# Hybrid decoder step: the rotation of q and k moved from a matmul per projection tile to packed rows

## The diff under test

The matmul with `rot` and the arithmetic after it go. ScalarE copies q and k from PSUM straight into one array `qk` of 128 x 1600 floats (two copies for each tile of q). When k is copied, ScalarE issues six transfers that bring the 2 x 16 turning rows, each 1600 long, into a packed array of 128 x 400: once in order, once with the halves of each pair exchanged. VectorE turns them with three operations behind step 4 of the scan (after the gate of step 3), and ScalarE issues two transfers that bring the rows back into `qk`. TensorE's transposes of k (`ktok`) and the scores behind them wait for these; `ktok` now stands behind za2 and za3, and ScalarE's gates for these two stand behind the issue of the transfers back. Buffers of the old form are laid out anew, and the ring of five PSUM banks loses the five rotation jobs.

```diff
 
-C_ID, C_ROT, C_COS, C_SIN = 0, 128, 256, 576
-C_MP, C_MS, C_SEL, C_END = 896, 1152, 1536, 1664
+ROW = 400
+C_ID, C_COS, C_SIN = 0, 128, 128 + ROW
+C_MP, C_MS, C_SEL, C_END = 928, 1184, 1568, 1696
 
...
     ang = pos[None, :] * inv[:, None]
-    c[:, C_COS:C_COS + TOK] = 1.0
-    for kv in range(KV):
-        a = kv * HD
-        for d in range(half):
-            c[a + d, C_COS:C_COS + TOK] = c[a + d + half, C_COS:C_COS + TOK] = np.cos(ang[d])
-            c[a + d, C_SIN:C_SIN + TOK] = -np.sin(ang[d])
-            c[a + d + half, C_SIN:C_SIN + TOK] = np.sin(ang[d])
-            c[a + d + half, C_ROT + a + d] = c[a + d, C_ROT + a + d + half] = 1.0
+    for p in range(P):
+        h, d, piece = p // 32 % 2, p // 4 % half, p % 4
+        tok = np.concatenate([np.tile(np.arange(SEQ), NQ),
+                              (SEQ + T * np.arange(NB)[:, None, None] + np.arange(T) + 0 * np.arange(NQ)[:, None]).ravel(),
+                              np.arange(TOK)])[piece * ROW:(piece + 1) * ROW]
+        c[p, C_COS:C_COS + ROW] = np.cos(ang[d, tok])
+        c[p, C_SIN:C_SIN + ROW] = np.sin(ang[d, tok]) * (1.0 if h else -1.0)
...
         ident = const[:, C_ID:C_ID + P]
-        rot = const[:, C_ROT:C_ROT + P]
-        cos, sin = const[:, C_COS:C_COS + TOK], const[:, C_SIN:C_SIN + TOK]
+        cos, sin = const[:, C_COS:C_COS + ROW], const[:, C_SIN:C_SIN + ROW]
...
         h_lo = sb("h_lo", [P, KT, TOK], F32R)
-        hn = sb("hn", [P, 2, TOK])
-        hf = sb("hf", [P, 2, TOK])
+        hh = sb("hh", [P, 4 * P + 2 * ROW])
+        hn = hh[:, 0:2 * TOK].rearrange("p (n t) -> p n t", n=2)
...
         pt = sb("pt", [P, 2, 4 * GC * T])
-        qT = sb("qT", [P, NQ, SEQ])
-        qs = sb("qs", [P, NB, NQ, T])
-        kT = sb("kT", [P, TOK])
-        qraw, rt = hn, hf
+        qk = sb("qk", [P, (NQ + 1) * TOK])
+        qT = qk[:, 0:NQ * SEQ].rearrange("p (i n) -> p i n", i=NQ)
+        qs = qk[:, NQ * SEQ:NQ * TOK].rearrange("p (b i t) -> p b i t", b=NB, i=NQ)
+        kT = qk[:, NQ * TOK:]
+        vraw = hn[:, 0, :]
+        pairs = hh[:, 4 * P:].rearrange("p (n x) -> p n x", n=2)
...
             return h_ready, l * (KT + 2) + k + 2 + k // 4
+
+        def rope_rows(v, d, n):
+
+            return qk[v * HD + d:v * HD + d + n, :]
+
+        def pair_rows(n, v, d, count):
+
+            p = v * 64 + 4 * d
+            return pairs[p:p + 4 * count, n, :]
 
...
         H_ready, fin_ready = sem("H_ready"), sem("fin_ready")
+        rope_in, rope_done, rope_back = sem("rope_in"), sem("rope_done"), sem("rope_back")
         gate_tanh = sem("gate_tanh")
...
 
-            def rope(l, n):
-                job = f"rope{n}"
-                if (l, n) == (0, 0):
-                    pe.wait_ge(rest_in, 16)
-                pe.wait_ge(*work.room(l, job))
-                pe.wait_ge(*proj.taken(l, f"q{n}" if n < 4 else "k"))
-                mm(work.bank(l, job)[:, 0:TOK], rot, qraw[:, n % 2, :], True, True).then_inc(work.filled(l, job), 1)
-
             def turn_B(l, n):
...
                 for n, rows in enumerate((P, P, NS)):
-                    ins = nc.tensor.transpose(b[0:rows, n * P:(n + 1) * P], qraw[:, 1, n * P:n * P + rows], ident)
+                    ins = nc.tensor.transpose(b[0:rows, n * P:(n + 1) * P], vraw[:, n * P:n * P + rows], ident)
                 ins.then_inc(work.filled(l, "vT"), 1)
...
                     modulations(l, f"q{m}")
-                    if m:
-                        rope(l, m - 1)
                     for n in TURNED_AFTER[l].get(f"q{m}", ()):
...
 
-                rope(l, 3)
                 project(l, "k")
...
                 project(l, "v")
-                rope(l, 4)
                 values(l)
...
 
+                for m in range(2, 4):
+                    project(l, f"za{m}")
+                    modulations(l, f"za{m}")
+
                 pe.wait_ge(*work.room(l, "ktok"))
-                pe.wait_ge(*work.taken(l, "rope4"))
+                pe.wait_ge(rope_back, (l + 1) * 32)
                 b = work.bank(l, "ktok")
...
                 nc.tensor.transpose(b[0:NS, P:2 * P], kT[:, SEQ:TOK], ident).then_inc(work.filled(l, "ktok"), 1)
-
-                for m in range(2, 4):
-                    project(l, f"za{m}")
-                    modulations(l, f"za{m}")
 
...
                     act.wait_ge(*proj.ready(l, job))
-                    if n >= 2:
-                        act.wait_ge(*work.taken(l, f"rope{n - 2}"))
-                    fn(qraw[:, n % 2, :], proj.bank(l, job)[:, 0:TOK], ACT.Copy).then_inc(proj.emptied(l, job), 1)
+                    src = proj.bank(l, job)[:, 0:TOK]
+                    if n < 4:
+                        step.add(fn(qT[:, n, :], src[:, 0:SEQ], ACT.Copy))
+                    fn(qs[:, :, n, :] if n < 4 else kT if job == "k" else vraw,
+                       src[:, SEQ:].rearrange("p (b t) -> p b t", b=NB) if n < 4 else src,
+                       ACT.Copy).then_inc(proj.emptied(l, job), 1)
 
...
                 hi_part(l, 10)
+                for m in range(4):
+                    act.wait_ge(*proj.taken(l, f"q{m}"))
+                act.wait_ge(*proj.taken(l, "k"))
+                step.wait()
+                for v in range(KV):
+                    act.dma_start(pair_rows(0, v, 0, 16), rope_rows(v, 0, 16)).then_inc(rope_in, 16)
+                    for h in range(2):
+                        act.dma_start(pair_rows(1, v, 8 * h, 8), rope_rows(v, 8 - 8 * h, 8)).then_inc(rope_in, 16)
                 if l:
...
                                               Ksb[h * GC:(h + 1) * GC, :, 0:P - s * GC]).then_inc(skew_in, 16)
+                act.wait_ge(rope_done, l + 1)
+                for v in range(KV):
+                    act.dma_start(rope_rows(v, 0, 16), pair_rows(0, v, 0, 16)).then_inc(rope_back, 16)
+
+                for m in range(2, 4):
+                    gate(m, f"za{m}")
+                    hi_part(l, 12 + m)
+                    if m == 3:
+                        modulation_rows(l, 4)
                 act.wait_ge(*work.ready(l, "ktok"))
...
 
-                for m in range(2, 4):
-                    gate(m, f"za{m}")
-                    hi_part(l, 12 + m)
-                    if m == 3:
-                        modulation_rows(l, 4)
                 def exponentials(g, heads=range(KV)):
...
 
-                def rope(n):
-
-                    job = f"rope{n}"
-                    if n:
-                        dve.wait_ge(*work.taken(l, f"rope{n - 1}"))
-                    dve.wait_ge(*proj.taken(l, f"q{n}" if n < 4 else "k"))
-                    step.add(tt(rt[:, 0, :], qraw[:, n % 2, :], cos, ALU.mult))
-                    dve.wait_ge(*work.ready(l, job))
-                    own(tt(rt[:, 1, :], work.bank(l, job)[:, 0:TOK], sin, ALU.mult))
-                    if n < 4:
-                        step.add(tt(qT[:, n, :], rt[:, 0, 0:SEQ], rt[:, 1, 0:SEQ], ALU.add))
-                        tt(qs[:, :, n, :], samples(rt[:, 0, :]), samples(rt[:, 1, :]), ALU.add)\
-                            .then_inc(work.emptied(l, job), 1)
-                    else:
-                        tt(kT[:, :], rt[:, 0, :], rt[:, 1, :], ALU.add).then_inc(work.emptied(l, job), 1)
+                def rope():
+
+                    dve.wait_ge(rope_in, (l + 1) * 96)
+                    step.add(tt(pairs[:, 0, :], pairs[:, 0, :], cos, ALU.mult))
+                    own(tt(pairs[:, 1, :], pairs[:, 1, :], sin, ALU.mult))
+                    tt(pairs[:, 0, :], pairs[:, 0, :], pairs[:, 1, :], ALU.add).then_inc(rope_done, 1)
 
...
                             "p (r b i) -> p r i b", r=2, b=NB)).then_inc(work.emptied(l, "h0"), 1)
-                    rope(m)
                     if l and m == 0:
...
                     carriers(0, 1)
-                    rope(3)
                     carriers(0, 2)
...
                 if l:
-                    rope(3)
                     lo_part(l, 10)
...
                         lo_part(l, 11)
-                        rope(4)
+                    if k == 4:
+                        rope()
                     if k in GATES_AT:
...
```

More of the change, by code:

```diff
@@ L153, in work_jobs @@
             jobs += [(0, f"at{x}") for x in range(4)] + [(0, f"CT{n}") for n in range(4)]
-            jobs += [(l, x) for x in ("WB0", "WB1", "WB2", "WB3", "WB4", "WB5", "rope0", "WB6", "rope1", "WB7", "h0",
-                                      "rope2")]
-        else:
-            jobs += [(l, x) for x in ("WB0", "WB1", "WB2", "WB3", "rms", "WB4", "WB5", "rb", "WB6", "WB7", "rope0",
-                                      "rope1", "h0", "rope2")]
+            jobs += [(l, x) for x in ("WB0", "WB1", "WB2", "WB3", "WB4", "WB5", "WB6", "WB7", "h0")]
+        else:
+            jobs += [(l, x) for x in ("WB0", "WB1", "WB2", "WB3", "rms", "WB4", "WB5", "rb", "WB6", "WB7", "h0")]
         if ahead:
@@ L161, in work_jobs @@
         jobs += [(l, f"S{n}") for n in range(8)]
-        jobs += [(l, x) for x in (("kcT0", "kcT1", "rope3", "rope4", "vT", "K0") if l == 0 else
```

(8 more changed lines are left out.)

## The program it belongs to

```python
def rope_partial(x, pos):            # ROT_DIM = 16, half = 8
    ...
    x1 = x[..., :half]
    x2 = x[..., half:ROT_DIM]
    return jnp.concatenate([x1 * cos - x2 * sin, x2 * cos + x1 * sin, x[..., ROT_DIM:]], axis=-1)

def decoder_layer(x, c, pos, attend, ...):
    ...
    h = rms_norm(x, norm_g) * (1.0 + scale) + shift
    proj = h @ w_in
    q, k, v, za, u, zs = jnp.split(proj, SPLIT_IDX, axis=-1)
    q = rope_partial(q.reshape(Bn, L, N_Q_HEADS, HEAD_DIM), pos)
    k = rope_partial(k.reshape(Bn, L, N_KV_HEADS, HEAD_DIM), pos)
    v = v.reshape(Bn, L, N_KV_HEADS, HEAD_DIM)
    ya = attend(q, k, v, sinks)
    ys, hT_re, hT_im = s5_branch(u, h0_re, h0_im, ...)
    mix = jnp.concatenate([ya * jax.nn.silu(za), ys * jax.nn.silu(zs)], axis=-1)
    x = x + gate * (mix @ w_out)
    return x, k, v, hT_re, hT_im
```

## The kernel as it stood

| | before |
|---|---|
| median of 3 runs | 397.97 us (394.71 to 398.49) |
| profiled execution | 399.38 us, span 397.6 us |
| granted TensorE clock, mean | 0.961 |
| PE busy | 360.7 us (91%) |
| PEld busy | 316.2 us (80%) |
| DVE busy | 310.5 us (78%) |
| ACT busy | 192.0 us (48%) |
| POOL busy | 64.8 us (16%) |

### Its profile

How to read it: one execution, slowest core, us unless ns; L and a number is a source line. 1 busy time by engine, 2 the same in 40 slices (tenths; PEclk the granted TensorE clock), 3 DMA queues, 4 the chain that set the end, 5 groups by cost and what they waited for, 6 DMA issues and landing times.

```text
span 397.6 us, 8246 instructions
## 1 busy us (share of the span) xinstructions
PE 360.7 (91%) x3122; PEld 316.2 (80%) x3122; DVE 310.5 (78%) x712; ACT 192.0 (48%) x411; POOL 64.8 (16%) x58
## 2 busy tenths in 40 slices
PE   0995789999999799999999769999998999999992
PEld 0472579888889597987989769999996897879992
DVE  1649799987899946898599876899699569966863
ACT  2354165355463116887335545326632189762432
POOL 3200000020000460000499800000000000002430
PEclk9999889999999789999999959999999999999998
DMA  8999927899839966973994072583996369512303
GB/s 232 296 347 376 216 60 250 262 146 191 265 113 249 242 208 167 333 154 98 286 314 91 3 236 69 124 133 111 243 202 170 51 179 352 152 54 60 101 2 133
DMA packets 125127, 72.27 MB, mean 182 GB/s; under 512 B 63386, under 2 KB 111606, under 8 KB 124991
## 3 DMA queue, kind: packets, MB, share of 16 engines
q1 hardware_dynamic: 111118, 65.05, 61.9%
q10 hardware_dynamic: 13968, 6.69, 7.7%
HBM read 64.74 MB, written 6.59 MB: 179 GB/s over the span
## 4 chain that ended last, share of the span: by engine, by line
PE 55%; DVE 17%; DMA 9%; SPq 7%; ACT 5%; issue 3%; ACTq 2%; DVEq 0%
PE bank L694 50%; DMA raw<-in_w_in 5%; DVE w_lo L1701 3%; SPq L539 2%; DMA R<-in_w_ada 2%; DMA R<-in_x_sample 2%; PE bank L716 2%; ACTq L1465 2%; PE bank L1091 1%; ACT w_hi L1275 1%; SPq L533 1%; SPq L596 1%; DVE sqsum L1649 1%; DVE R L2084 1%; PE bank L801 1%
## 5 line engine op out<-in xcount | busy, mean ns | idle before, releaser
L694 PE MATMUL bank<-h_hi,w_hi 128*128 128x320 f32 x448 | 139.3, 323 | 10.2 <-DVE h_lo L1904 10.0
L694 PE MATMUL bank<-h_lo,w_hi 128*128 128x320 f32 x448 | 135.5, 315 | 0.0
L694 PEld LDWEIGHTS bank<-h_hi,w_hi 128*128 128x128 f32 x448 | 86.6, 193 | 17.1 <-issue 11.3
L694 PEld LDWEIGHTS bank<-h_lo,w_hi 128*128 128x128 f32 x448 | 86.8, 194 | 0.2
L694 PE MATMUL bank<-h_hi,w_lo 128*128 128x320 f32 x448 | 82.3, 313 | 0.4 <-DVE w_lo L1701 0.4
L694 PEld LDWEIGHTS bank<-h_hi,w_lo 128*128 128x128 f32 x448 | 71.1, 192 | 0.7 <-DVE w_lo L1701 0.7
L1701 DVE TENSOR_TENSOR w_lo<-raw,w_hi 128x1024 fp32r<-128x1024 f32 x50 | 62.8, 1258 | 9.7 <-ACT w_hi L1275 9.4
L1275 ACT ACTIVATE w_hi<-raw 128x1024 fp32r<-128x1024 f32 x50 | 52.7, 1054 | 32.5 <-DMA raw<-in_w_in 16.8
L2361 POOL TENSOR_TENSOR ga<-xT,fing 128x320 f32<-128x320 f32 x4 | 6.5, 1632 | 141.2 <-DVE xT L2239 141.2
L694 PE MATMUL bank<-R,Gm 128*128 128x96 f32 x128 | 18.8, 312 | 4.0 <-DVE R L2084 4.0
L2104 DVE CUSTOM_DVE_ANT_0 R<-bank,const,small 128x128 f32<-128x128 f32 (+2 forms) x40 | 14.1, 411 | 9.7 <-PE bank L694 9.7
(11 more groups left out here) (331 smaller groups left out, 624.4 us busy)
## 6 DMA issues: line engine op xcount, KB each, us to landing
R<-in_w_ada SPq DMA_DIRECT2D x34, 512.0 KB, 6.6
raw<-in_w_in SPq DMA_DIRECT2D x32, 256.0 KB, 5.9
raw<-in_w_in SPq DMA_DIRECT2D x14, 512.0 KB, 6.6
raw<-in_w_out SPq DMA_DIRECT2D x32, 128.0 KB, 3.9
raw<-in_w_out SPq DMA_DIRECT2D x16, 256.0 KB, 4.6
raw<-in_w_ada SPq DMA_DIRECT2D x4, 512.0 KB, 8.4
R<-in_w_in SPq DMA_DIRECT2D x4, 512.0 KB, 11.6
raw<-in_w_glu SPq DMA_DIRECT2D x4, 512.0 KB, 5.3
```

Of the source, the lines that this page charges most:

```text
L694: return nc.tensor.matmul(out_, lhsT, rhs, start=start, stop=stop, skip_group_check=free)
```

## Measured

New time over old: 1.0173, so slower.

The change makes the kernel slower: 404.42 us (median of 4 runs, 401.58 to 406.93) against 397.40 us beside it (4 runs, 394.71 to 398.49), a ratio of 1.0173 with a 95% interval of 1.0115 to 1.0230. The profiled execution took 406.93 us, its span is 405.1 us (before: 397.6 us), and the mean granted clock of TensorE is 0.942 (before: 0.961).

What follows compares the result with a forecast made beforehand. The prediction took the end of the scan on VectorE as the bound and summed 397.97 - 2.1 (first layer) - 0.6 (second layer) = 395.3 us; it forecast 395.5 us, range 390.5 to 401.5.

Steps and rivals of the forecast that it cites:

- What bounds the stretch: End of the scan on VectorE: TensorE stands 2.9 us before `H_ready` in the first layer, 1.1 us in the second.
- 2.46 us freed on VectorE by rotation 3: First layer, between carriers and scan: VectorE busy without a gap, so rotation 3, from 99.40 to 101.86, frees 2.46 us.
- 0.4 us for the new rotation: First layer, behind the scan's start: three operations of 400 columns take about 1.8 us, replacing rotation 4's 1.4 us.
- net gain 2.1 us: First layer: time freed by rotation 3 less the extra for the new rotation, 2.1 us gained.
- net gain 0.6 us: Second layer: TensorE's gain from dropped rotation matmuls, less six issues on ScalarE and the slower rotation, 0.6 us gained.
- 1.5 us gained by three rotation matmuls of TensorE that go: Second layer, TensorE: three matmuls, at most 0.70 us each, gain about 1.5 us and bring next weight loads forward.
- Against it stand six issues on ScalarE ahead of the copy of v and the next high part: Second layer, ScalarE's queue: a cost set against TensorE's gain, given no size of its own.
- the slower rotation: Second layer, VectorE: a cost named beside the six issues on ScalarE, given no size of its own.
- The way to the other side: Two transfers back land at 9.7 us, TensorE waits for `ktok`, 402 us; slower by over 1% had chance 0.22.
- held likeliest: Transfers back into `qk` land in about 5 us, just in time, giving 395.5 us.
- the sum: Whole kernel: 397.97 us less 2.1 us (first layer) and 0.6 us (second layer), giving 395.3 us.

## Looking back

### Why the prediction was wrong

**The main cause.** ScalarE issues the six transfers that bring the turning rows between its copy of k and its copy of v, and the issues take 5.3 us of its queue in the first layer and 4.2 us in the second. The copy of v, the gate of za0 and the high parts of weights stand behind them in program order; TensorE stands 3.0 and 2.3 us for the copy of v, VectorE 3.8 and 2.3 us for the gate inside the scan. So the end of the scan comes 33.23 and 29.62 us after the copy of k, where without the six it comes at 29.07 and 26.43 us: 4.2 and 3.2 us. With the same six (and the waits ahead of them) issued by the idle GpSimd in place of ScalarE, and every transfer and byte kept, the kernel took 397.95 us (0.9954 of the kernel before, 95% interval 0.9912 to 0.9996) where the change took 403.92 us on the same chip (1.0114, 1.0010 to 1.0219). The issue time is shown as the cause by that run; a kernel without the six (1.0009, 0.9957 to 1.0061) agrees.

**What bounds the stretch** was named as the end of the scan on VectorE, with 2.9 and 1.1 us of TensorE's waiting to gain. That is where the loss arose, so the place was right. It was not seen that the scan itself holds two gates that come from TensorE over ScalarE, and so cannot run ahead of them.

**First layer: 2.46 us freed on VectorE by rotation 3, less 0.4 us for the new rotation, net gain 2.1 us.** The 2.46 us were read as work without a gap; 0.97 us of them was VectorE's wait for the matmul with `rot`, which went too. The freed time was there: the scan starts 3.92 us after the copy of k, where it started 6.35 us after it. But VectorE then waited 3.84 us for the gate of za0. The step that failed here is that the six issues were not charged in this layer at all, where they take 5.3 us and the end of the scan comes 4.2 us later for them. Without them the end of the scan does come 1.4 us earlier than before (29.07 against 30.46 us), so the term had the right sign and was too large. The new operations were sized well: 0.57 us each for 400 columns, 1.6 us together where 1.8 us were put.

**Second layer: net gain 0.6 us**, from 1.5 us gained by three rotation matmuls of TensorE that go. The step that failed is "Against it stand six issues on ScalarE ahead of the copy of v and the next high part": it was put together with the slower rotation at about 0.9 us (1.5 less 0.6 us) without a row for the length of such an issue. The trace of the kernel before held some: ScalarE's eight issues of skewed rows there took 0.63 to 1.07 us each, 0.73 us in the median, and six of that length are 4.4 us (an estimate). Measured, they took 4.2 us, and they delay the end of the scan by 3.2 us there (29.62 against 26.43 us). The gain set against them was also not found: even without the six the scan ends 0.9 us later than before (26.43 against 25.51 us). By the traces that is the place of the rotation: the old fifth one stood ahead of the gate (1.3 us), and VectorE did not wait for the gate; the new one stands behind it (1.6 us), and even without the six VectorE now comes early to the gate and waits there 0.8 us, and 0.4 us more for the next high part. This is read from the traces; no run tried it.

**The way to the other side** was named as the transfers back, landing in up to 9.7 us, with 402 us. The measured 404.42 us came near that time, but mostly by another way. Landing took 7.6 us in the median, where 5 us was held likeliest, and TensorE waited 1.5 us for it in the first layer (2.9 us when the change was profiled again) and not at all in the second. The kernel without the two back took 401.26 us, ratio 1.0060 (1.0013 to 1.0108); with the six left out too, leaving out the two back moves the ratio from 1.0009 (0.9957 to 1.0061) to 0.9917 (0.9870 to 0.9964) and the median only from 396.80 to 396.10 us. So what the two back cost lies between about 0.7 us by the medians and 0.9% (3.7 us) by the ratios, and the intervals overlap; the trace shows 1 us at the first state-space matmuls. For the rest the runs do not separate their issues on ScalarE, their traffic and the clock of TensorE, and it stays open.

**What was not in the sum** is TensorE's clock. Behind each standing for the copy of v the granted clock fell, to a mean of 0.57 and 0.58 in stretches of 4 us there (109 to 113 and 290 to 294 us). In the first layer the 64 matmuls of the state-space kernels behind the copy of v took 3.62 us with the change, against 1.96 us with the six on GpSimd's queue, where the clock stayed at 1.00:

```profile
108.93 3.62 PE L702 MATMUL bank<-Gm,Bblk 128*32 128x128 f32 x64
...
108.69 1.96 PE L703 MATMUL bank<-Gm,Bblk 128*32 128x128 f32 x64
```

This is part of what the six cost: of the 4.1 us by which the gate comes later in the first layer, 2.5 us are the later copy of v (6.00 against 3.52 us after the copy of k) and 1.7 us these slower matmuls; in the second layer 1.7 us of 3.2 us are the copy of v, and the other 1.5 us lie between it and the gate, where that clock fell.

### What to carry to other kernels

An issue of a transfer is work on the queue of the engine that issues it, and everything behind it in that engine's program waits: charge it with a measured length (0.6 to 1.3 us each on ScalarE here), at the place in the program where it stands, before the bytes and the landing are looked at. Ask of the queue what stands behind the issue and who waits for that; if it is on the path, give the issue to an engine that is idle there, since moving the six within the same queue won only part of the loss back here (402.52 us, ratio 1.0080, against 1.0114 to 1.0173 for the change). And time freed on the engine that ends last is gained only up to the next thing that this engine waits for.

### What the runs showed of the hardware

- A transfer from 8 or 16 rows of 1600 floats to 32 or 64 rows of 400 (50 and 100 KB) took ScalarE's queue 0.60 to 1.29 us to issue, and GpSimd's 0.54 to 0.70 us; four plain stores of 64 KB from 128 rows took ScalarE 0.36 to 0.62 us in the kernel before. The Trainium skill, "DMA: Bandwidth & Descriptors", section "Issuing engines are not separate DMA queues", says that issuing from several engines saves only the time to initiate a transfer, "which is usually small relative to the DMA itself". The traces agree that only the issue time was at stake: with the six on GpSimd's queue the scan ended where it ends without them, to within 0.05 us. One issue there was small beside the 4.1 to 4.3 us (medians) to landing, but six in a row ahead of waiting work were not: 6.0 us of the kernel.
- TensorE's granted clock fell to half after it had stood 3.0 and 2.3 us for the copy of v in the profile of the change. At the end of the second layer's scan it stayed at 1.00 after standing 1.09, 1.84, 1.85 and 1.92 us (32 matmuls in 3.81 us) and fell after 1.79, 1.81, 1.85 and 2.13 us (6.71 to 7.07 us), one time for each of the eight profiles. The same idle time can cost 3 us or nothing in a given run.
- At the end of the first layer's scan such a fall seems to have cost little: where the 32 matmuls took 6.51 to 7.05 us (four profiles, the kernel before with 6.87 us among them), TensorE went on to the end of the state-space outputs without a stop; with the change they took 3.81 us, but some 7 us behind them TensorE stood 2.6 us for nothing that the profile shows. Why it stood stays open.
